# Group-aligned weight slots, early first weights and a moved transpose in a mixture-of-experts stage

### Which function is being tuned?

```python
def hierarchical_moe(h, w_gr, b_gr, w_er, b_er, w_gate, w_up, w_down):
    ...
    g_idx = jnp.argmax(p_group, axis=-1)                  # one of 4 groups
    sel = jnp.take_along_axis(e_logits, g_idx[:, None, None], axis=1)[:, 0]
    p_in = jax.nn.softmax(sel, axis=-1)
    top_v, top_i = lax.top_k(p_in, TOP_K_IN_GROUP)        # 2 of the group's 4 experts
    ...
    for e in range(N_EXPERTS):                            # 16 experts, 1024 -> 512 -> 1024
        a = jax.nn.silu(t @ w_gate[e]) * (t @ w_up[e])
        y = y + gates[:, e:e + 1] * (a @ w_down[e])
```

### What was edited?

The tiles are packed anew. Slot g now gets the tiles of group g's four experts, starting with the group's first expert at the slot's first position. Tiles of a group that do not fit its 12 positions go to positions that other slots have left over. As each slot's first expert is then fixed (4g), the first weights of the four slots are loaded by plain DMAs from SyncE's queue, as soon as the converted weights and the buffers are there, instead of by indirect ones after the router. The router gets more steps on VectorE for the new placement (counts per group, overflow, the tile that a position holds), its one-hot compares are split into smaller pieces, and the weight indices are now computed after the table for the rows rather than before it. On TensorE the four transposes of the previous tile's hidden activations move from behind the up matmuls to between gate and up. The zeroing of the first four row buffers is left out, and the placeholder for empty tiles changes with it.

```diff
+        sp.wait_ge(converted, converted.all())
+        sp.wait_ge(res_mm, res_mm.all())
+        for i in range(NSLOT):
+            if i == 2:
+                sp.wait_ge(route_mm, route_mm.all())
+            if i == 3:
+                for k in range(4):
+                    sp.wait_ge(row_stored[k], row_stored[k].all())
+            rows = slice(4 * i * 128, (4 * i + 1) * 128)
+            e.dma_start(out=wgu[i], in_=wgu_d[rows, :]).then_inc(first_gu[i].at(by=16), 16)
+            e.dma_start(out=wdn[i], in_=wdn_d[rows, :]).then_inc(first_dn[i].at(by=16), 16)
...
-        for k in range(4):
-            e.memset(hrow[k], 0.0).then_inc(rows_zeroed.at(k), 1)
         po.wait_ge(converted, converted.all())
-        po.wait_ge(res_mm, res_mm.all())
         for k in range(4):
             po.wait_ge(row_stored[k], row_stored[k].all())
-        po.wait_ge(route_mm, route_mm.all())
-        po.wait_ge(route_v, route_v.no("idxw"))
-        load_gu(0)
-        load_dn(0)
-        load_gu(1)
         po.wait_ge(route_v, route_v.all())
-        po.wait_ge(rows_zeroed, rows_zeroed.no(3))
         for i in range(4):
             gather(i)
-        load_dn(1)
-        load_gu(2)
         for k in (4, 5):
             e.memset(hrow[k], 0.0).then_inc(rows_zeroed.at(k), 1)
-        load_dn(2)
         po.wait_ge(rows_zeroed, rows_zeroed.all())
         gather(4)
-        load_gu(3)
         gather(5)
-        load_dn(3)
...
-        pe.wait_ge(route_v, route_v.no("values"))
-        pe.wait_ge(route_a, route_a.no("VP"))
         for k in range(32):
-            if k == 16:
-                pe.wait_ge(route_v, route_v.no("B", 1))
+            if k % 16 == 0:
+                pe.wait_ge(route_v, route_v.no("values", k // 16))
+                pe.wait_ge(route_a, route_a.no("VP", k // 16))
             i = e.matmul(ps[2][:, 0:2 * NTILE], lhsT=B1[:, k, :], rhs=V1[:, k, :], start=(k == 0), stop=(k == 31))
...
+        def turn_hidden(i):
+            pe.wait_ge(a_done, a_done.no(i))
+            if i >= 1:
+                pe.wait_ge(aT_done, aT_done.no(i - 1))
+            for fb in range(4):
+                m = e.transpose(out=psb[7][:, fb * 128:(fb + 1) * 128], in_=ab[i % 2][:, fb * 128:(fb + 1) * 128], identity=ident)
+            m.then_inc(a_turned.at(i), 1)
...
+                if i < NSLOT:
+                    pe.wait_ge(first_gu[slot], first_gu[slot].all())
+                else:
+                    pe.wait_ge(got_gu[slot], got_gu[slot].no(i))
...
                     m.then_inc(gu_mm.at(i, w), 1)
-            if i >= 1:
-                pe.wait_ge(a_done, a_done.no(i - 1))
-                if i >= 2:
-                    pe.wait_ge(aT_done, aT_done.no(i - 2))
-                for fb in range(4):
-                    m = e.transpose(out=psb[7][:, fb * 128:(fb + 1) * 128], in_=ab[(i - 1) % 2][:, fb * 128:(fb + 1) * 128], identity=ident)
-                m.then_inc(a_turned.at(i - 1), 1)
-            if i + 1 < n_sent:
-                turn_rows(i + 1)
+                    if w == 0 and i >= 1:
+                        turn_hidden(i - 1)
+                if i + 1 < n_sent:
+                    turn_rows(i + 1)
+            else:
+                turn_hidden(i - 1)
             if i >= 1:
                 slot = tiles[i - 1][1]
                 ws = wdn[slot]
-                pe.wait_ge(got_dn[slot], got_dn[slot].no(i - 1))
...
+        e.tensor_reduce(out=cnt, in_=ov.rearrange("p (g e) -> p g e", e=4), axis=AX.X, op=ALU.add).then_inc(route_v.at("cnt"), 1)
         e.tensor_tensor(out=c16, in0=rcst[:, R_LT:R_LT + 256].rearrange("p (e f) -> p e f", f=16),
                         in1=ov.unsqueeze(1).broadcast_to([128, 16, 16]), op=ALU.mult).then_inc(route_v.at("cumc"), 1)
+        after("cnt")
+        e.tensor_tensor(out=fit, in0=cnt, in1=rcst[:, R_CAP:R_CAP + 4], op=ALU.min).then_inc(route_v.at("fit"), 1)
         after("cumc")
         e.tensor_reduce(out=cum, in_=c16, axis=AX.X, op=ALU.add).then_inc(route_v.at("cum"), 1)
+        after("fit")
+        e.tensor_tensor(out=over, in0=cnt, in1=fit, op=ALU.subtract).then_inc(route_v.at("over"), 1)
...
+        e.tensor_tensor(out=cx, in0=extra.unsqueeze(2).broadcast_to([128, NTILE, 4]), in1=upto.unsqueeze(1).broadcast_to([128, NTILE, 4]),
+                        op=ALU.is_ge).then_inc(route_v.at("cx"), 1)
...
+        after("held")
+        for k in range(2):
+            i16 = slice(16 * k, 16 * k + 16)
+            e.tensor_tensor(out=A1[:, i16], in0=tileb[:, i16].unsqueeze(2).broadcast_to([128, 16, NTILE]),
+                            in1=held.unsqueeze(1).broadcast_to([128, 16, NTILE]), op=ALU.is_equal).then_inc(route_v.at("A", k), 1)
+            after("A", k)
+            e.tensor_tensor(out=V1[:, i16, NTILE:2 * NTILE], in0=A1[:, i16], in1=rcst[:, R_TOK + 16 * k:R_TOK + 16 * k + 16].unsqueeze(2).broadcast_to([128, 16, NTILE]),
+                            op=ALU.mult).then_inc(route_v.at("values", k), 1)
+
+        ct = kflat.bitcast(F32)[:, 0:NTILE * 16].rearrange("p (a e) -> p a e", e=16)
+        e.tensor_tensor(out=ct, in0=heldf.unsqueeze(2).broadcast_to([128, NTILE, 16]),
+                        in1=cumi.unsqueeze(1).broadcast_to([128, NTILE, 16]), op=ALU.is_ge).then_inc(route_v.at("edc"), 1)
         e.memset(same, 0.0).then_inc(route_v.at("same0"), 1)
         after("edc")
         e.tensor_reduce(out=ed, in_=ct, axis=AX.X, op=ALU.add).then_inc(route_v.at("ed"), 1)
+        after("values", 1)
+        dv.wait_ge(route_a, route_a.no("VP", 1))
+        e.tensor_tensor(out=A1, in0=A1, in1=iotab[:, 0:NTILE].unsqueeze(1).broadcast_to([128, 32, NTILE]), op=ALU.mult).then_inc(route_v.at("slotc"), 1)
         after("ed")
-
-        for slot in range(NSLOT):
-            e.tensor_tensor(out=same[:, slot * PER + 1:(slot + 1) * PER], in0=ed[:, slot * PER + 1:(slot + 1) * PER],
-                            in1=ed[:, slot * PER:(slot + 1) * PER - 1], op=ALU.is_equal).then_inc(route_v.at("same", slot), 1)
-        dv.wait_ge(route_v, route_v.no("same", NSLOT - 1))
+        e.tensor_tensor(out=by_slot(same)[:, :, 1:PER], in0=by_slot(ed)[:, :, 1:PER], in1=by_slot(ed)[:, :, 0:PER - 1], op=ALU.is_equal).then_inc(route_v.at("same"), 1)
+        after("slotc")
+        e.tensor_reduce(out=tilef, in_=A1, axis=AX.X, op=ALU.add).then_inc(route_v.at("slot"), 1)
+        after("same")
         e.scalar_tensor_tensor(out=ed, in0=same, scalar=32.0, in1=ed, op0=ALU.mult, op1=ALU.add).then_inc(route_v.at("edskip"), 1)
+        after("slot")
+        e.tensor_scalar(out=tilef, in0=tilef, scalar1=128.0, scalar2=None, op0=ALU.mult).then_inc(route_v.at("start"), 1)
```

More of the change, by code:

```diff
@@ L81 @@
 R_IOTA, R_STRI, R_TOK, R_PRI, R_THR, R_LT, R_P = 0, 128, 256, 288, 292, 308, 564
-R_W = 566
+R_BASE, R_CAP, R_STEP, R_LE = 566, 570, 574, 578
+R_W = 594
 def _make_consts():
@@ L104, in _make_route_consts @@
     c[:, R_THR:R_THR + 16] = 128 * np.arange(16)
+    c[:, R_THR] = -1
     c[:, R_LT:R_LT + 256] = (np.arange(16)[None, :] < np.arange(16)[:, None]).reshape(1, 256)
@@ L107, in _make_route_consts @@
     c[:, R_P + 1:R_P + 2] = p + 1
+    c[:, R_BASE:R_BASE + 4] = PER * np.arange(4)
+    c[:, R_CAP:R_CAP + 4] = [PER, PER, PER, PER - 1]
+    c[:, R_STEP:R_STEP + 4] = [0, 0, -1, 100]
+    c[:, R_LE:R_LE + 16] = (np.arange(4)[None, :] <= np.arange(4)[:, None]).reshape(1, 16)
     return c
@@ L381, in build_program @@
     RU = rsb[1]
-    B1 = mflat[:, 12288:16384].rearrange("p (i b) -> p i b", b=128)
+    B1 = eta[:].rearrange("p (i b) -> p i b", b=128)
     V1 = h2flat[:, 12288:12288 + 3072].rearrange("p (i a) -> p i a", a=2 * NTILE)
@@ L476, in build_program @@
     got_dn = [signal(f"got_dn{i}") for i in range(4)]
+    first_gu = [signal(f"first_gu{i}") for i in range(4)]
+    first_dn = [signal(f"first_dn{i}") for i in range(4)]
     got_rows = [signal(f"got_rows{i}") for i in range(6)]
@@ L546, in build_program, with by_slot, over_slot @@
     empty, where = RU[:, 272:272 + NTILE], RU[:, 320:320 + NTILE]
+    held = RU[:, 368:392].bitcast(BF16)
     tileb, rowb = RU[:, 416:432].bitcast(BF16), RU[:, 432:448].bitcast(BF16)
+    cnt, fit, over, upto, shift, first, bound, gain = (RU[:, 448 + 4 * i:452 + 4 * i] for i in range(8))
+    extra, place, spare, heldf = (cmpb[:, 448 + NTILE * i:448 + NTILE * (i + 1)] for i in range(4))
+    def by_slot(v):
+        return v.rearrange("p (s n) -> p s n", n=PER)
+    def over_slot(v):
+        return v.unsqueeze(2).broadcast_to([128, NSLOT, PER])
     def sp_program(sp):
@@ L1067, in pe_program @@
                 ws = wgu[slot]
-                pe.wait_ge(got_gu[slot], got_gu[slot].no(i))
+                if i < NSLOT:
+                    pe.wait_ge(first_gu[slot], first_gu[slot].all())
+                else:
+                    pe.wait_ge(got_gu[slot], got_gu[slot].no(i))
                 pe.wait_ge(xT_done, xT_done.no(i))
@@ L1089, in pe_program @@
                 ws = wdn[slot]
-                pe.wait_ge(got_dn[slot], got_dn[slot].no(i - 1))
+                if i - 1 < NSLOT:
```

(98 more changed lines are left out.)

### What does the profiler show before the change?

One profiled execution on the slowest core, in us unless ns is written; L12 is line 12 of the kernel. 1 busy time (PEld: TensorE's weight loads), 2 busy tenths in 40 slices (PEclk: granted clock), 3 DMA queues, 4 the chain that ended last, 5 costly groups with the idle time before them and its releaser, 6 DMA issues.

```text
span 1251.9 us, 20425 instructions; the slowest of 8 cores (1235.3 to 1251.9 us)
## 1 busy us (share of the span) xinstructions
PE 1021.8 (82%) x7133; PEld 539.7 (43%) x7133; DVE 526.0 (42%) x872; ACT 604.5 (48%) x969; POOL 227.6 (18%) x269
## 2 busy tenths in 40 slices
PE   1899999999989888899999889717979999999200
PEld 0455445545446555564444335313434444444100
DVE  1343533453554425437554357761222222222246
ACT  2465788766667677774444653202323333333000
POOL 1011100000001000000000000125443444442342
PEclk9899999999899899999999899958999999999655
DMA  9483998587879999999999301149697676867599
GB/s 209 113 201 75 121 124 122 90 131 116 142 129 144 132 115 132 125 119 137 116 113 113 63 10 68 59 176 313 216 323 258 231 297 217 302 199 295 184 322 349
DMA packets 51714, 209.74 MB, mean 168 GB/s; under 512 B 14715, under 2 KB 15515, under 8 KB 39584
## 3 DMA queue, kind: packets, MB, share of 16 engines
q0 software_dynamic: 33568, 149.23, 62.2%
q1 hardware_dynamic: 15408, 50.37, 12.1%
q10 hardware_dynamic: 2640, 8.85, 1.8%
HBM read 332.92 MB, written 88.34 MB: 337 GB/s over the span
## 4 chain that ended last, share of the span: by engine, by line
PE 72%; DMA 10%; DVE 8%; issue 5%; ACT 3%; POOL 2%; DVEq 0%; ACTq 0%; POOLq 0%; SPq 0%
PE ps L1075 11%; PE ps L952 9%; PE ps L834 9%; PE ps L933 8%; PE ps L1099 6%; PE ps L807 5%; PE ps L983 4%; DMA mixT<-yrows,idxy 4%; PE ps L904 3%; PE ps L909 3%; PE ps L912 2%; DMA mixT<-wgu,idxw 2%; DMA big<-wvp 2%; PE ps L915 2%; PE ps L765 2%
## 5 line engine op out<-in xcount | busy, mean ns | idle before, releaser
L1178 ACT ACTIVATE et<-ps 128x1024 bf16<-128x1024 f32 x240 | 209.1, 897 | 89.6 <-PE ps L909 41.7
L933 PE MATMUL ps<-big,et 128*128 128x129 bf16 x1632 | 137.9, 225 | 20.8 <-DVE aux L1392 18.3
L933 PEld LDWEIGHTS ps<-big,et 128*128 128x128 bf16 x1632 | 103.0, 100 | 51.3 <-issue 50.0
L834 PE MATMUL ps<-mixT,wrall 128*128 128x512 bf16 x512 | 122.3, 383 | 1.5 <-DVE big L1359 1.5
L952 PE MATMUL ps<-wrall,mixT 128*128 128x512 bf16 x512 | 116.7, 379 | 3.0 <-DVE mixT L1448 3.0
L1116 ACT ACTIVATE et<-big 128x1024 bf16<-128x1024 f32 x50 | 52.7, 1055 | 88.7 <-DVE big L1422 73.3
L1242 ACT ACTIVATE rs<-ps 128x1024 bf16<-128x1024 bf16 x47 | 48.1, 1023 | 96.6 <-PE ps L1060 93.1
L1590 DVE COPY bt<-ps 128x512 bf16<-128x512 bf16 x47 | 20.0, 425 | 151.4 <-PE ps L1083 148.5
L1359 DVE SCALAR_TENSOR_TENSOR big<-ps,par_sb,rs 128x512 bf16<-128x512 f32 x64 | 48.0, 751 | 82.2 <-ACT rs L1166 82.1
L1251 ACT ACTIVATE sq<-ps 128x512 bf16<-128x512 f32 x47 | 28.1, 597 | 105.0 <-PE ps L1075 99.3
L834 PEld LDWEIGHTS ps<-mixT,wrall 128*128 128x128 bf16 x512 | 50.2, 99 | 61.3 <-issue 4.2
(11 more groups left out here) (224 smaller groups left out, 1739.5 us busy)
## 6 DMA issues: line engine op xcount, KB each, us to landing
wgu<-w_exp POOLq DMA_DIRECT2D x32, 1024.0 KB, 22.3
big<-x SPq DMA_DIRECT2D x32, 512.0 KB, 16.3
wdn<-w_exp POOLq DMA_DIRECT2D x16, 1024.0 KB, 22.7
yrows<-big SPq DMA_DIRECT2D x32, 512.0 KB
out<-big ACTq DMA_DIRECT2D x16, 512.0 KB, 7.6
yrows<-kTc SPq DMA_DIRECT2D x15, 512.0 KB
wrall<-wqk POOLq DMA_DIRECT2D x16, 256.0 KB, 12.5
hrows<-aux SPq DMA_DIRECT2D x16, 256.0 KB, 2.0
```

Source lines behind the costliest of these rows:

```text
L834: i = e.matmul(bank, lhsT=wsl[:, c, :], rhs=hT[:, c, tg * 512:(tg + 1) * 512], start=(c == 0), stop=(c == 7))
L933: m = e.matmul(acc(c, t), lhsT=et[:, c, (i - i0) * 128:(i - i0 + 1) * 128], rhs=vaug[:, j, PAIRS[p][c], 0:129], start=(j == 0 and (t == 0 ...
L1178: e.activation(out=et[:, :, 0:ncol], in_=psS[k % 2][:, :, 0:ncol], func=AF.Exp).then_inc(exp_done.at(p, n), 1)
```

### What were the times without the change?

| | us |
|---|---|
| median of 3 runs (lowest, highest) | 1256.4 (1255.75, 1258.81) |
| profiled execution, its own time | 1253.58 |
| its span on the slowest core (core 0) | 1251.9 |
| spans of the eight cores | 1235.3 to 1251.9 |
| TensorE busy | 1021.8 (82%) |
| VectorE / ScalarE / GpSimd busy | 526.0 / 604.5 / 227.6 |
| first gate matmul of the experts starts at | 848.21 |
| end of the last down matmuls, about | 1167 |

### What was expected?

The prediction took TensorE to set the experts' stage's time (47 turns of 6.35 us, 298 of 319 us). It summed 1256.4 - 19 (turn) + 0 (start) + 7 (later switches) - 3 (first-load wait) to about 1241 us, range 1229 to 1252.

### Faster or slower?

The edit saved 0.75% of the run time.

The changed kernel took 1247.07 us (median of 5 runs, 1245.73 to 1250.09) against 1257.78 us for the kernel before beside it (1255.75 to 1258.81): a ratio of 0.9925, 95% interval 0.9909 to 0.9941, about 10 us faster. The profiled execution has a span of 1245.9 us on core 0; the eight cores lie between 1209.0 and 1245.9.

The account below looks back on a forecast made before the run.

Parts of the forecast that it names:

- The start: Start of the experts' stage: about zero net change, from a longer router path and a quieter DMA at the first gather.
- the forecast's own two terms: Before the experts' stage: some 6 us more for the router's path, perhaps 3 us back from a quieter DMA.
- The transposes between gate and up take a wait out of every turn: TensorE, experts' stage: the hidden-activation copy wait (17.5 us over 46 turns) goes; turn 6.35 to about 5.95 us; sum takes -19.
- The longer router: Between table and first gather: weight and result indices now stand there, with added passes costing some 6 us.
- a quieter DMA: At the first gather: less DMA traffic gives perhaps 3 us back against the longer router.
- The first-load wait goes: TensorE, experts' stage: the 3.2 us wait on a first weight load disappears, counted as 3 us less.
- The switches fall together: Slots' first expert switches coincide in positions 2 and 3: 10 to 20 us waiting on the worst core replaces 7.2, +7.
- DMA moves at most about 333 GB/s: Experts' stage: DMA's ceiling; one 3.1 MB expert switch fits a 24 us round, two need 28 us, four 47 us.
- The pricing of a round: Four turns last 24 us and carry 3 MB plus 3.1 MB per switch; four switches together mean 23 us of waiting.

### Why was the prediction right, and what it mis-sized?

The forecast was 1241 us, within 1229 to 1252, with 0.87 for faster. The kernel took 1247.07 us, faster by 0.75% (ratio 0.9925, 0.9909 to 0.9941). Sign and range held; the gain was 10 us where about 15 were forecast. That the sum came so near is in part luck, as its terms were off against each other: the shorter turn gave 23.5 us where 19 were forecast, and the weights with the slow clock behind them took 13 us where 4 were forecast (7 for the later loads, less 3 for a first one). The start came out at about zero as forecast, but not by the forecast's own two terms, 6 us more and 3 us less, which add up to 3.

- **The transposes between gate and up take a wait out of every turn: right, and a little larger than said.** The forecast put the turn at about 5.95 us instead of 6.35 and the term at 19 us. The 17.5 us wait for the copy fell to 1.2 us, and an undisturbed turn takes 5.85 us, so 47 turns save 23.5 us. The 0.1 us a turn beyond the recorded wait is mostly in the eight down matmuls behind it, which took 1.89 us after the wait and 1.73 without one. With this part alone on the old kernel, the time was 1239.94 us (ratio 0.9867, 0.9827 to 0.9906), better than the whole change.
- **The longer router: too dear.** The forecast had 6 us more before the first gather and 3 us given back by a quieter DMA. The router grew by about 2 us (31.4 to 33.4 us) and the time from the last index to the first gate matmul fell by 1.6 us (9.6 to 8.0). The net, about zero, was right: +0.4 us. The forecast counted the added passes over the table and the indices, and not what left the way before the table: the old chain of weight indices stood in front of it, and the compares now run in pieces between other steps.
- **The first-load wait goes: right.** No tile waits for a first weight any more. With the four loads held back until the middle of the router, the kernel took 1252.61 us and the start of the stage 5.5 us more, because the first row gathers then shared the DMA engines with 12.6 MB of weights.
- **The switches fall together: the right mechanism, undersized.** The forecast charged 7 us more of waiting, against the 3 us of the first-load wait. On average over the cores all waits for weights rose from 5.1 to 13.2 us, and those for loads after the first from 3.4 to 13.2. The clock comes on top, which the sum left out: around the end of the 5.2 us wait on core 0 the granted clock was 0.51 for 7 us, and 0.85 over the 20 us from there, which is 3 us lost (20 x 0.15). What is left of the stage after 47 full-speed turns and the waits was 310.3 - 298.4 - 5.1 = 6.8 us before and 299.9 - 275.0 - 13.2 = 11.7 us after. So of the 23.5 us that the shorter turns saved, the stage gave back 8.1 us to waits and 4.9 us to the clock and the rest of the remainder, and 10.4 us came out (the sum by rounded numbers is 10.5).
- **DMA moves at most about 333 GB/s: too low.** That figure came from one 13 us window of the kernel before. The same trace has a stretch with its DMA engines full at 394 GB/s (below), and the full windows shown of the changed kernel lie between 308 and 371. By 394 GB/s four switches in a round need 40 us, not 47.

**The main cause.** The gain is the shorter turn; what limits it is that weight loads come in bunches. Two causes add up there, and the halves tell them apart. The shorter turn alone leaves the loads less time and raised the waits for loads after the first from 3.4 to 6.9 us. The new placement with the old turn raised them to 6.7 us, and both together to 13.2, more than the two rises added up. The new placement starts every slot with a whole expert, so the slots change experts in nearby rounds, and the first and last rounds load no weights, although it moves fewer bytes (203.48 MB on core 0 in the whole kernel, 209.74 before). On one core (core 4) both placements load 12 experts after the first four; at the shorter turn the old placement waited for none of them and the new one 14.8 us. Bunched loads don't always cost that much, though: six cores of the changed kernel load 12 experts each, and their waits run from 3.1 to 19.6 us. With the transposes put back behind the up matmuls, so that only placement, router and early loads are left, the kernel took 1262.58 us, slower than before (1.0052, 1.0035 to 1.0070). That bunching makes the waits was shown by itself: 12 weight loads at fixed positions gave 1268.4 us with all four slots switching together, and 11 of them spread over the rounds 1229.11 us, with 28.8 against 0.6 us of waits per core. A changed kernel that loads no weights after the first four experts took 1224.17 us, so spread loads cost some 5 us of time (the difference of two ratios, 0.9735 and 0.9772, whose intervals overlap) and bunched ones, as the router asks for them and with one or two loads more, some 18 us on top.

**What the forecast missed.** The pricing of a round as its bytes over 333 GB/s against 24 us says rightly that four switches in a round make TensorE wait. It is not good for sizes: it gives 23 us of wait for such a round, and the run showed about 10 (28.8 us over three rounds). For two switches it gives 28 us against 24, and the spread kernel, which has two in one round, waited 0 to 2.2 us per core in its whole stage. And the forecast treated the change as one thing; summed by halves it would have shown that placement with early loads has only the first-load wait to win (3.2 us on core 0, 1.7 on average) and bunching to lose.

Three things stay open. The slowest core decides, and which one it is changes from execution to execution, with the length of the parts before the stage too (router start at 801 to 813 us in the changed kernel's profile), so single spans of it say little. Placement was not separated from early loads in a run with the router of before. And why cores with equally many loads wait so differently is not known: it can be how the rounds fall or what the other cores move at that moment, and no run sets these apart.

### What carries over to other kernels?

When weights are reloaded on several buffers while the compute goes on, mean DMA load says little: take the bytes of each round against the time of a round, and let the buffers change in different rounds. Making the compute of a round shorter moves that limit, so a gain of one engine should be charged with the waits it uncovers and with the slow clock that can follow them. A change made of two ideas should be priced and tried as two, since one can be paying for the other.

### What did the runs show of the hardware?

- A transpose group between two matmul groups with no wait around it costs only its own time: 0.22 us for four and 0.45 us for eight of 128 by 128 in the 5.85 us turn.
- In the 20 to 30 us windows that hold or follow weight waits of 4 us and more, the mean granted clock was 0.83 to 0.87 in the cases shown, and 1.00 where there was no wait; around a 2.5 us wait on core 0 it stayed at 1.00. On average over the cores TensorE spent 7.8 us of the stage at 1.2 GHz before and 18.4 us after. A longer weight wait thus costs more than its length.
- TensorE ran through stretches with full DMA engines at full speed, as long as no slot's load was due. So did core 6 of the changed kernel, the fastest one (stretch, length, busy time of PE, PEld, DVE, ACT and POOL with counts, granted clock, DMA share, GB/s):

```profile
930.00:950.00 20.00, 19.89 (x119) 10.16 (x120) 6.30 (x11) 7.84 (x11) 9.99 (x11) 1.00 1.01 331
950.00:975.00 25.00, 24.84 (x153) 12.90 (x154) 7.62 (x14) 9.01 (x13) 12.83 (x13) 1.00 1.02 371
```

and core 0 of the kernel before, with a little waiting:

```profile
990.00:1020.00 30.00, 28.32 (x166) 14.10 (x165) 8.30 (x15) 10.91 (x15) 14.10 (x15) 1.00 1.00 394
```

The Trainium skill, "DMA: Bandwidth & Descriptors", section "Where 436 GB/s comes from", puts the HBM limit of one core at about 358 GB/s, half of what two cores share. Most full windows here stay below it (308 to 350 GB/s); 371 GB/s over 25 us and 394 over 30 us are above, and what the neighbouring core moved at those moments is not known from these traces.
